# A modulation product whose four 512-column quarters go to four column quarters of TensorE

### Which function is being tuned?

```python
mod_ctx = (silu(c_ctx) @ w_mod + b_mod)     # w_mod is 1024 x 6144
mod_lat = (silu(c) @ w_mod + b_mod)

# trunk_layer, once for each of the two groups
shift1, scale1, gate1, shift2, scale2, gate2 = split(mod, 6)
h = rmsnorm(x, norm1_g) * (1.0 + scale1) + shift1
p = h @ w_in
...                                          # Fourier mixer, retention
x = x + gate1 * (concat(A, B) @ w_out)
h2 = rmsnorm(x, norm2_g) * (1.0 + scale2) + shift2
x = x + gate2 * moe(h2)                      # 16 experts
```

### Which lines change?

The conditioning is padded from 2 to 32 columns with zeros (GpSimd clears the tile first). The four 512-column pieces of a load go to the four 32-column quarters of the array, and so to partitions 0, 32, 64 and 96 of a single PSUM bank; two banks take turns from group to group. A finished group is copied as one tile of 128 partitions x 512 columns and turned with four 128x128 transposes into a PSUM tile of its own, which the next group overwrites. VectorE picks the two live columns of each quarter. The first turning now stands ahead of the first transposes of x, and the second group is copied and turned three slices later.

```diff
             WR = 4
             COLS = 2 * D
+            COND = 32
...
-            mrow = sb("mrow", [2, COLS], F32, c)
-            cond = sb("cond", [P, NK, 2], F32, c)
+            mrow = sb("mrow", [P, COLS // 4], F32, c)
+            cond = sb("cond", [P, NK, COND], F32, c)
...
-            mod = ps("mod", [2, 4, 512], c)
-            small = ps("small", [P, 512], c)
-            mps = small[:, 0:96].rearrange("p (j r) -> p j r", r=2)
-            vps = small[:, 128:208]
+            mod = [ps(f"mod{i}", [P, COLS // 4], c) for i in range(2)]
+            small, turned = ps("small", [P, 512], c), ps("turned", [P, 512], c)
+            vps = small[:, 0:80]
...
                         g, k = n // NK, n % NK
-                        if g and k == 0:
-                            pe.wait_ge(a_row, g)
+                        if g >= 2 and k == 0:
+                            pe.wait_ge(a_row, g - 1)
                         pe.wait_ge(a_w[n % WR], 16 * (n // WR + 1))
                         for q in range(4):
-                            mm = pe.matmul(mod[:, q, :], cond[:, k, :], wm[:, n % WR, q * 512:(q + 1) * 512],
-                                           start=(k == 0), stop=(k == NK - 1))
+                            mm = pe.matmul(mod[g % 2][q * COND:(q + 1) * COND, :], cond[:, k, :],
+                                           wm[:, n % WR, q * 512:(q + 1) * 512], start=(k == 0), stop=(k == NK - 1),
+                                           skip_group_check=True)
                         mm.then_inc(a_wused, 1)
...
-                        for j in range(COLS // P):
-                            mm = pe.transpose(mps[:, g * (COLS // P) + j, :], mrow[:, j * P:(j + 1) * P], ident[0:2, 0:2])
+                        for b in range(4):
+                            mm = pe.transpose(turned[:, b * P:(b + 1) * P], mrow[:, b * P:(b + 1) * P], ident[:])
...
                     for m in range(NK):
+                        if m == 0:
+                            mod_columns(0)
                         for n in range(3 * m, 3 * m + 3):
                             h_tiles(n)
-                        if m == 0:
-                            mod_columns(0)
                         for n in range(NK + 2 * m, NK + 2 * m + 2):
                             mod_rows(n)
-                        if m == NK // 2 - 1:
+                        if m == NK - 2:
                             mod_columns(1)
...
+                    act.wait_ge(a_zero, 1)
...
-                        act.activation(mrow[:].rearrange("r (q c) -> r q c", q=4), mod[:], ACT.Copy).then_inc(a_row, 1)
+                        act.activation(mrow[:], mod[g % 2][:], ACT.Copy).then_inc(a_row, 1)
...
-                        if n == 3 * NK // 2 - 1:
+                        if n == 2 * NK - 1:
                             take_rows(1)
...
+                    gp.memset(cond[:], 0.0).then_inc(a_zero, 1)
...
-                        dve.tensor_tensor(out, mps[:, per * g:per * (g + 1), :], bm, ALU.add).then_inc(a_mod, 1)
+                        new = turned[:].rearrange("p (b q r) -> p q b r", b=4, q=4)[:, :, :, 0:2]
+                        four = "p (q b) r -> p q b r"
+                        dve.tensor_tensor(out.rearrange(four, q=4), new, bm.rearrange(four, q=4), ALU.add).then_inc(a_mod, 1)
...
-                        if n == 3 * NK // 2 + 2:
+                        if n == 3 * (NK - 1) - 1:
                             take_mod(1)
```

More of the change, by code:

```diff
@@ L179, in build @@
             a_scale, a_tp, a_hi, a_full, a_lo = sem("a_scale"), sem("a_tp"), sem("a_hi"), sem("a_full"), sem("a_lo")
-            a_half = sem("a_half")
+            a_half, a_zero = sem("a_half"), sem("a_zero")
             groups = [(k, g) for k in range(NK) for g in range(3)]
```

### What does the profiler show before the change?

How to read it: one execution, slowest core, us unless ns; L and a number is a source line. 1 busy time by engine, 2 the same in 40 slices (tenths; PEclk the granted TensorE clock), 3 DMA queues, 4 the chain that set the end, 5 groups by cost and what they waited for, 6 DMA issues and landing times. The chain is left out here.

```text
span 3147.7 us, 53853 instructions
## 1 busy us (share of the span) xinstructions
PE 2963.6 (94%) x21335; PEld 2829.0 (90%) x21335; DVE 1970.5 (63%) x2870; ACT 1706.5 (54%) x2765; POOL 344.0 (11%) x433
## 2 busy tenths in 40 slices
PE   8999998989389999999999999999999999999994
PEld 2699997768289999999999999999999999999994
DVE  1334332132557778777777877777777777777773
ACT  2322221133256666666666666666666666666663
POOL 2234332022200000000000000000000000000002
PEclk9999998989589999999999999999999999999997
DMA  8411102044378888878888887888888888888884
GB/s 321 134 38 30 36 28 69 23 165 147 100 219 260 263 255 263 265 245 273 258 262 260 259 265 247 273 257 264 260 258 266 251 269 255 264 260 261 255 261 156
DMA packets 629011, 668.59 MB, mean 212 GB/s; under 512 B 23649, under 2 KB 610225, under 8 KB 625714
## 3 DMA queue, kind: packets, MB, share of 16 engines
q1 hardware_dynamic: 621106, 644.49, 64.4%
q0 software_dynamic: 7680, 20.98, 3.1%
HBM read 633.39 MB, written 31.98 MB: 211 GB/s over the span
## 5 line engine op out<-in xcount | busy, mean ns | idle before, releaser
L1211 DVE TENSOR_TENSOR w_lo<-rawW,w_hi 128x1024 fp32r<-128x1024 f32 x1050 | 1273.8, 1223 | 232.5 <-ACT w_hi L1206 217.6
L1206 ACT ACTIVATE w_hi<-rawW 128x1024 fp32r<-128x1024 f32 x1056 | 1105.8, 1059 | 141.3 <-PE psD L1388 136.0
L1375 PE MATMUL psG<-X,w_hi 128*128 128x320 f32 x2816 | 746.9, 348 | 5.4 <-DVE X L1581 5.4
L1375 PE MATMUL psU<-X,w_hi 128*128 128x320 f32 x2816 | 743.0, 347 | 0.0
L1386 PE MATMUL psD<-hid,w_hi 128*128 128x320 f32 x2816 | 730.9, 347 | 0.0
L1377 PE MATMUL psG<-X,w_lo 128*128 128x160 f32 x2816 | 668.4, 237 | 0.0
L1388 PE MATMUL psD<-hid,w_lo 128*128 128x160 f32 x2816 | 667.2, 237 | 0.0
L1377 PE MATMUL psU<-X,w_lo 128*128 128x160 f32 x2816 | 667.1, 237 | 0.0
L1377 PEld LDWEIGHTS psG<-X,w_lo 128*128 128x128 f32 x2816 | 539.8, 192 | 0.0
L1388 PEld LDWEIGHTS psD<-hid,w_lo 128*128 128x128 f32 x2816 | 537.9, 191 | 0.0
L1377 PEld LDWEIGHTS psU<-X,w_lo 128*128 128x128 f32 x2816 | 537.9, 191 | 0.0
(11 more groups left out here) (226 smaller groups left out, 3286.9 us busy)
## 6 DMA issues: line engine op xcount, KB each, us to landing
rawW<-in_w_gate SPq DMA_DIRECT2D x352, 512.0 KB, 4.9
rawW<-in_w_up SPq DMA_DIRECT2D x352, 512.0 KB, 4.9
rawW<-in_w_down SPq DMA_DIRECT2D x320, 512.0 KB, 4.8
wm<-in_w_mod SPq DMA_DIRECT2D x24, 1024.0 KB, 5.1
rawW<-in_w_down SPq DMA_DIRECT2D x64, 256.0 KB, 4.1
raw<-in_w_in SPq DMA_DIRECT2D x32, 192.0 KB, 2.4
rawc<-catT SPq DMA_DIRECT2D x10, 512.0 KB, 5.8
acc<-x SPq DMA_DIRECT2D x10, 512.0 KB, 2.7
```

Source lines behind the costliest of these rows:

```text
L1206: act.activation(w_hi[:, n % SPLIT, :], raw[:, n % RAW, :], ACT.Copy).then_inc(f_hi, 1)
L1211: eng.tensor_tensor(w_lo[:, n % SPLIT, :], raw[:, n % RAW, :], w_hi[:, n % SPLIT, :].bitcast(F32), ALU.subtract).then_inc(f_lo, 1)
L1375: pe.matmul(out[:, f, 0:2 * C], hi[:, k, f * P:(f + 1) * P], X[:, x, :], start=(x == 0), stop=False, skip_group_check=True)
```

### How fast was the old version?

| | before |
|---|---|
| time, median of 3 runs | 3155.08 us |
| profiled execution: its own time / its span | 3149.47 us / 3147.7 us |
| mean granted TensorE clock | 0.968 |
| TensorE busy, whole span | 2963.6 us (94%) |
| modulation products (L222), 192 records | 86.2 us busy, first start 8.1 us, last start 113.3 us |
| copies of modulation rows (L273), 3 | 5.6 us busy |
| transposes of x (L241), 80 | 10.5 us busy |
| time from issue to landing of a w_mod load | 4.7 to 15.9 us, median 5.1 us |

### What did the forecast say?

TensorE bounds the modulation stage before, transfers after, at 4.9 us a slice. The stage ends near 89 us, 33 us earlier; less 4 us given back, 29 us gained: 3126 us, range 3115 to 3148.

### Faster or slower?

The kernel now needs 1.1% less time.

The changed kernel takes 3116.4 us (median of 4 runs, 3114.68 to 3119.48) against 3152.94 us for the kernel before, measured beside it. The ratio is 0.9885, 95% interval 0.9868 to 0.9902: faster by 36.5 us.

What follows compares the result with a forecast made beforehand.

Steps and rivals of the forecast that it cites:

- TensorE, not the transfers: Modulation stage before the change, from about 43 us on: TensorE sets the pace, 7.03 us of products per two w_mod loads.
- transfers take over: Modulation stage after the change: two loads of 1.05 MB at 425 GB/s take 4.9 us a slice and set the pace.
- the cost of a load: TensorE products of one w_mod load: second records wait for their first, quarters overlap, so 1.76 us instead of 3.5.
- The give-back of 4 us: Modulation stage: 4 us taken off the 33 us gain for stalls between chains and a lower clock in TensorE's pauses.
- 79 forecast: End of the modulation products: about 38 us, 2 us of hand-over and eight slices of 4.9 us, against 113.86 before.
- the 4 us that the prediction had added for these rows: Tail behind the last product: w_in rows land just behind the last load, some 4 us more.
- 0.6 was forecast: Tail behind the last product: small transposes shrink from 1.86 us to about 0.6 us.
- The other side: Modulation stage: quarters don't overlap, a load stays at 3.5 us, about 3152 us, no change; within 0.3% had chance 0.15.

### Why was the prediction right, and where a step of it was not?

**The main cause.** Before, TensorE set the pace of the modulation stage: per slice (the transposes of x for one part of the contraction, then two w_mod loads) the loads cost 7.03 us of products. In four column quarters the products run beside each other, and a load takes 1.06 us instead of 3.5. The stage then ends at 89.45 us instead of 121.88, and the kernel is faster by 36.5 us (ratio 0.9885, 0.9868 to 0.9902). With layout, copies, transposes and banks of the change kept but each product as wide as the array, a load took 3.5 us again and the kernel 3142.48 us: 26 of the 36.5 us, or 25.6 of the 32.4 us of the stage, are the overlap.

**What bounds the kernel before.** The prediction said TensorE, not the transfers. That held: with half of the w_mod bytes left out, the kernel before still needed 8.20 us a slice, its stage ended only 4.7 us earlier, and it took 3142.88 us.

**What bounds it after.** The prediction said that transfers take over, at 4.9 us a slice and 425 GB/s. The trace has 4.86 us and 426 GB/s, with TensorE waiting for loads. Leaving half of the bytes out there brought the slice to 4.16 us and the kernel to 3103.6 us. With half of the bytes the next limit showed, the chain from VectorE over ScalarE to GpSimd.

**The step that failed: the cost of a load.** Each float32 product leaves two records in the profile. The prediction expected the second one to hold up the next quarter, so that a load would take four record times, 1.76 us. It takes 1.06 us: the trace shows four matmul records started together, and the other four together about 0.47 us later (1.06 us less the 592 ns of the last record). No quarter's first record waits for another quarter; whether a second record waits for its own first or for all four, these rows can't tell. The Trainium skill, TensorE: Matmul & The Clock Gate, Part 3 (Packing small matmuls), has matmuls of different tiles start about 4 ns one after another; the trace agrees in that four records are under way in the first 0.12 us, and resolves no finer here. The error cost nothing in the sum, since both costs lie below the pace of the transfers: a kernel with only two products beside each other, at 1.84 us a load, took 3117.22 us against 3116.4. At that cost TensorE had no idle time left in most slices, so a dearer load would have counted.

**The give-back of 4 us was not there.** The prediction summed up to a stage end of 89 us, then took 4 us off the gain for stalls between the chains and for a low clock. The last product ended at 79.25 us (79 forecast) and the stage at 89.45. Of the 10.2 us between, the last copy of modulation rows started 6.8 us behind the product: ScalarE first converted w_in rows that had only just landed. Before, the copy had started 2.6 us behind the last product, so this is 4.2 us more, the 4 us that the prediction had added for these rows. The four transposes behind it took 1.11 us where 0.6 was forecast, as the granted clock was 0.50 by then (at 39.48 us, with the clock at 1.00, four took 0.66).

TensorE did run the first loads slowly: a load's eight records took 1.93 us at 8.13 us and 1.07 us from 37.70 us on. But a load with its x tiles came every 4.9 us there, so the slower engine only waited less. Behind the pause of the tail the granted clock was 0.50, its 1.2 GHz level, until 94.4 us, 5.0 us of it behind the start of the projections; it had been 0.50 for a little longer there, from 121.8 to 127.6 us, at the same place in the kernel before, so nothing was lost against it. Without the give-back the prediction would have said 33 us for the stage, where 32.4 were measured.

The other 4.1 us of the 36.5 are not in the stage: 2.4 us lie behind it, in code that is the same in both kernels, and 1.7 us between the profiled executions and the medians; no row explains either, and executions of one kernel differ by 4.8 to 7.8 us. The forecast of 3126 us was 9.6 us above the measured 3116.4, near the fast end of its range (3115 to 3148): the 4 us given back, these 4.1 us, and 2.1 us by which the kernel before ran faster beside the changed one (3152.94) than at the forecast (3155.08), less 0.6 us of the stage. So the stage was sized well; 6.2 us of the miss were not foreseen by anything in the prediction, and lie within what executions of one kernel differ by.

**The other side was sized too small.** For quarters that don't overlap, the prediction had 3152 us, no change. The kernel with products as wide as the array is that case, and took 3142.48 us (ratio 0.9971, 0.9959 to 0.9982), its stage ending 6.9 us earlier. What was overlooked is mainly the middle of the stage: in the kernel before TensorE stood still for 1.96 us while the second group was copied, and spent about 1.1 us more on sixteen small transposes. With a second bank, and with the copy and the turning three slices later, it goes straight on, and four larger transposes cost 0.44 us: 2.7 us gained. The tail is 1.8 us shorter, the part ahead of the second group 0.8 us, and seven slices give 1.7 us, as one takes 7.96 us instead of 8.20. Those 0.24 us lie at the two changes between products and transposes of x: 1.09 us instead of 1.24 from the start of the transposes to the products, and 6.87 instead of 6.96 back. In the kernel with products as wide as the array both use the whole width of the array, in the kernel before they don't; that this is the cause was not tested.

### What carries over to other kernels?

When a matmul streams many columns past few weight columns, its time is the streaming: two loads took 7.03 us with 2 weight columns and with 128. Products placed in different column quarters share that time, float32 included: four took 1.06 us where one took 0.88 (7.03/8), and in a row of loads no more than one. Before pricing such a change, find the next limits below (bytes over the measured rate, and the chain through the other engines); the gain ends there, and here it made no measurable difference whether the packed load took 1.06 or 1.84 us. A result that sits on 128 partitions instead of 2 also makes its copy shorter (1.85 to 0.58 us here), and takes one bank instead of four, which leaves room for a second. The wait that is left then moves: here the last copy stands behind the conversion of w_in rows, 6.8 us behind the last product.

### What did the runs show of the hardware that was not expected?

- Four float32 products in four column quarters: 1.06 us a load against 3.5 us one after another (3.3 times). Where two loads stand in a row, as in the changed kernel with half of the bytes, they took 1.92 us, so the second added 0.86 us (4.1 times). In two halves: 1.84 us (1.9 times). The Trainium skill, TensorEngine Tiling (Array Packing), Key Properties, says that different tiles can execute in parallel; here the trace agrees for float32 products of 32 and of 64 columns.
- The clock column can miss a slow stretch at the head of a trace. In the kernel after it reads 1.00 in each of the first six loads, up to 34.8 us, while the product records there last 1032 to 1062 ns, against 592 to 617 ns later. The kernel with products in two halves of the array has such a load both ways (window, length, PE, PEld, DVE, ACT, POOL, PEclk, DMA share, GB/s):

```profile
8.00:12.00 4.00, 3.68 (x8) 0.85 (x8) 0.00 (x0) 2.30 (x4) 0.00 (x0) 1.00 1.03 428
22.80:26.60 3.80, 3.61 (x8) 0.77 (x8) 2.64 (x4) 2.30 (x4) 0.00 (x0) 0.55 1.05 439
27.80:29.80 2.00, 1.94 (x8) 0.48 (x8) 0.00 (x0) 0.73 (x1) 0.00 (x0) 1.00 1.07 438
```

  The load at 8 us is as slow as the one at 22.8 us, where the column reads 0.55, and takes 1.9 times as long as the one at 27.8 us. The record's own length shows the low clock. The Trainium skill, TensorE: Matmul & The Clock Gate, Part 1, calls the throttled clock the default, which activity releases; the record lengths agree with that.
